# Order of the shared expert's down products and of the diagonal products in an MoE combine

**Trace summary.** How to read it: one execution, slowest core, us unless ns; L and a number is a source line. 1 busy time by engine, 2 the same in 40 slices (tenths; PEclk the granted TensorE clock), 3 DMA queues, 4 the chain that set the end, 5 groups by cost and what they waited for, 6 DMA issues and landing times.

```text
span 2299.2 us, 24921 instructions
## 1 busy us (share of the span) xinstructions
PE 2093.3 (91%) x9522; PEld 922.8 (40%) x9522; DVE 833.2 (36%) x1369; ACT 413.8 (18%) x802; POOL 217.9 (9%) x197
## 2 busy tenths in 40 slices
PE   5898889888999899998799999999798999999987
PEld 1344344533333344343344544445332333343433
DVE  1514653632111111112776868754431111111115
ACT  2102441111111111111221212211011111111121
POOL 0000000011111111110000001000021111111100
PEclk9899999889999999999999999999899999999998
DMA  9722651479999999997711111033499999999967
GB/s 355 255 82 80 213 184 51 167 310 408 402 407 415 419 410 369 403 406 270 251 40 37 55 36 36 0 124 147 190 387 396 410 406 400 416 401 376 411 272 277
DMA packets 153210, 613.70 MB, mean 267 GB/s; under 512 B 20395, under 2 KB 43043, under 8 KB 103556
## 3 DMA queue, kind: packets, MB, share of 16 engines
q1 hardware_dynamic: 126600, 545.01, 60.8%
q0 software_dynamic: 26496, 67.15, 7.5%
HBM read 586.76 MB, written 54.55 MB: 279 GB/s over the span
## 4 chain that ended last, share of the span: by engine, by line
PE 63%; DMA 17%; DVE 13%; issue 4%; ACT 2%; SPq 1%; DVEq 0%; POOL 0%; ACTq 0%; POOLq 0%; PEldq 0%
PE ps L1364 23%; DMA arena<-in_w_up 11%; PE ps L1383 10%; PE ps L924 5%; PE ps L1830 4%; PE ps L565 4%; PE ps L1641 3%; PE ps L1355 3%; PE ps L1905 3%; DMA modulation_rows<-in_w_up 2%; PE ps L407 2%; DVE arena L2025 2%; PE ps L1884 1%; PE ps L1628 1%; PE ps L549 1%
## 5 line engine op out<-in xcount | busy, mean ns | idle before, releaser
L1364 PE MATMUL ps<-arena 128*32 128x512 f32 (+2 forms) x2528 | 642.7, 612 | 42.2 <-DMA arena<-in_w_up 29.6
L1364 PEld LDWEIGHTS ps<-arena 128*32 128x32 f32 (+2 forms) x2528 | 210.7, 135 | 371.7 <-issue 369.2
L1383 PE MATMUL ps<-arena 128*32 128x512 f32 (+2 forms) x1696 | 334.1, 596 | 1.2 <-DVE arena L1493 1.2
L1487 DVE TENSOR_TENSOR arena<-arena,ps 128x256 f32<-128x256 f32 x92 | 56.4, 613 | 676.5 <-ACT arena L1433 676.5
L1364 PE MATMUL ps<-modulation_rows,arena 128*32 128x512 f32 (+2 forms) x864 | 245.4, 604 | 6.6 <-DMA arena<-in_w_up 6.5
L1531 POOL DMA_INDIRECT arena<-h_rows,arena x92 | 93.6, 1017 | 1254.4 <-PE ps L1355 641.7
L1383 PEld LDWEIGHTS ps<-arena 128*32 128x32 f32 (+2 forms) x1696 | 105.3, 129 | 164.6 <-issue 163.0
L1830 PE MATMUL ps<-features_major,arena 128*128 128x512 f32 x384 | 167.8, 593 | 1.6 <-DVE modulation_rows L1987 1.6
L1493 DVE COPY arena<-ps 128x512 f32<-128x512 f32 x92 | 63.7, 692 | 270.0 <-PE ps L1383 270.0
L1433 ACT ACTIVATE arena<-ps 128x256 f32<-128x256 f32 x92 | 35.4, 385 | 673.9 <-PE ps L1364 673.9
L1536 POOL DMA_INDIRECT expert_rows<-arena x92 | 96.7, 1052 | 351.4 <-DVE arena L1493 346.8
(11 more groups left out here) (315 smaller groups left out, 2055.2 us busy)
## 6 DMA issues: line engine op xcount, KB each, us to landing
arena<-in_w_down SPq DMA_DIRECT2D x128, 1024.0 KB, 14.3
arena<-in_w_gate SPq DMA_DIRECT2D x96, 1024.0 KB, 10.0
arena<-in_w_up SPq DMA_DIRECT2D x96, 1024.0 KB, 14.5
arena<-in_w_mod SPq DMA_DIRECT2D x24, 2048.0 KB, 9.8
modulation_rows<-in_w_gate SPq DMA_DIRECT2D x32, 1024.0 KB, 12.3
modulation_rows<-in_w_up SPq DMA_DIRECT2D x32, 1024.0 KB, 17.7
features_major<-expert_rows SPq DMA_DIRECT2D x44, 512.0 KB, 5.3
arena<-in_w_in_c SPq DMA_DIRECT2D x12, 1024.0 KB, 5.3
```

What stands on the lines that cost most here:

```text
L1364: mm = pe.matmul(ps[lo:hi, 2 + p, :].rearrange("p (h f) -> p h f", h=2), EXT[p][:, k, lo:hi], WGU[s][:, :, k, :], start=k == 0, stop=k == ...
L1383: mm = pe.matmul(ps[lo:hi, 5 + h, :], EAT[p][:, k, lo:hi], WD[s][:, k, h * 512:(h + 1) * 512], start=k == 0, stop=k == 1)
```

**Timings so far.**

| what | value |
|---|---|
| median time of 3 runs | 2295.61 us (2293.55 to 2305.05) |
| profiled execution: its own time | 2301.03 us |
| profiled execution: span | 2299.2 us |
| TensorE busy | 2093.3 us (91%) |
| VectorE busy | 833.2 us (36%) |
| ScalarE busy | 413.8 us (18%) |
| shared down products (L1628), all 64 | 592 ns median each |
| diagonal products (L1641), all 160 | 592 ns median each |

**Computes.**

```python
def expert_block(args):
    tok, wt, e = args
    xb = h[tok]
    a = jax.nn.silu(xb @ w_gate[e]) * (xb @ w_up[e])
    return (a @ w_down[e]) * wt[:, None].astype(h.dtype)
...
routed = jax.ops.segment_sum(out.reshape(n_slots, D), slot_tok, num_segments=T)
shared = (jax.nn.silu(h @ ws_gate) * (h @ ws_up)) @ ws_down
return shared + routed
...
x = x + g2 * moe(h2.reshape(B * L, D), *moe_p).reshape(B, L, D)
```

**Modification.** TensorE no longer waits for all twenty diagonal matrices ahead of the shared products. It forms the shared products of tiles 0 and 1, waits until banks 5 and 6 have been read out, forms those of tiles 2 and 3, and then waits for `moe_done`. Ahead of each tile's diagonal products it waits for that tile's five matrices. In the loop over extra passes TensorE now waits for each pass's read-out.

```diff
@@ pe_experts, over(i)
                         pe_turn_a(pe, l, n, p)
                         pe_down(pe, l, n, p, block, False)
+                        pe.wait_ge(sem(f"y_out_{l}"), n * 2 + 2)
             over_loop(pe, nov, over)
@@ pe_combine
-            pe.wait_ge(sem("score"), (l + 1) * (1 + NT * PK))
             pe.wait_ge(sem("ws_in"), 16 * (l + 2))
@@
             shared(0)
             shared(1)
+            pe.wait_ge(sem(f"y_out_{l}"), 2 * NP)
+            shared(2)
+            shared(3)
             pe.wait_ge(sem("moe_done"), l + 1)
             for m in range(NT):
-                if 1 <= m < NT - 1:
-                    shared(m + 1)
+                pe.wait_ge(sem("score"), l * (1 + NT * PK) + 1 + (m + 1) * PK)
                 for k in range(PK):
                     g = (l * NT + m) * TOP_K + k
                     pe.wait_ge(sem(f"cg{g % CG}"), g // CG * 16 + 16)
```

**Outcome.** About level: a run takes 0.27% more time than it did.

| | median us | runs | ratio to the kernel before (95% interval) |
|---|---|---|---|
| before | 2297.61 | 20 | |
| after | 2304.1 | 20 | 1.0027 (1.0016 to 1.0038) |

The change made the kernel slower by 0.27%; on 2297.6 us the ratio and its interval are 6.2 us (3.7 to 8.7). The profiled executions have almost the same span, 2299.2 before and 2299.5 after, so the two spans alone would tell nothing. What the change does is read from the stage in which it acts, in each layer from a common mark: the start of ScalarE's diagonal matrices, right behind the last expert pass. It is at 1049.69 and 2224.14 us before, at 1045.78 and 2220.59 after.

What follows compares the result with a forecast made beforehand. It took a loop of row fetches through six buffers, TensorE's diagonal products and VectorE's adds to set each combine's end; +1.5 us in layer 0 and about +1 in layer 1 sum to +2.5, so 2298 us, range 2292 to 2303.

Steps and rivals of the forecast that it cites:

- The direction and the small effect: Whole kernel: slower by 2.5 us, 2298 us; chance 0.94 of staying within 0.5%, 0.03 for each side beyond.
- The start of the products: Shared products in the combine: skipping the diagonal-matrix wait wins only 0.5 us, as down weights take 5.4 us to land.
- The delay of tile 0: Tile 0's diagonal products, behind all four pairs, begin 4.5 us later in layer 0 and 6.3 in layer 1.
- What the removed gaps give back: Between tiles, without pairs: a tile follows its predecessor after about 9.7 us instead of 12.0; two gaps give 4.6.
- The landing: Expert rows fetched in the combine: an estimated 4 to 5 us for a row to land.
- Which buffer frees which row: Six row buffers: a tile's third row goes into a buffer that the tile before frees at its end.
- The late waits: Row waits ahead of tile 3, 6.67 and 6.00 us, partly absorb the delay: layers end +1.5 and about +1 later.
- The prediction's strongest case for a gain: Combine: rows land well ahead, late waits vanish, TensorE runs through; some 6 us gained in layer 0, 4 in layer 1, 2286 us.

**Why the prediction was wrong in size.**

A row is here one load of 512 KB of expert rows, a pair the shared products of one tile (3.43 us of TensorE's time). Each layer's combine has four tiles; the mark is the start of ScalarE's diagonal matrices, right behind the last expert pass. Products are counted in entries of the trace, 20 for a tile's diagonal products and 8 for a pair.

**The direction and the small effect were right.** It said 2.5 us more than the 2295.6 then known, 2298 us, with a range to 2303. Measured were 2304.1 against 2297.6: 6.2 us by the ratio. Within 0.5%, as given the most chance, but above the range. Of the 6.1 us between 2298 and 2304.1, 2.0 are the base, which was the median of three runs and is 2297.6 over twenty; most of the rest is the effect, 6.2 us where 2.5 were forecast. On the base then known 6.2 us give 2301.8, inside the range; so the miss of the range is partly the base's, and the size of the effect was off by more than twice all the same.

**The start of the products: right.** It said that skipping the wait for the diagonal matrices wins only 0.5 us, since the shared down weights land 5.4 us after their issue. The products began 5.5 us (layer 0) and 5.2 us (layer 1) behind the mark instead of 6.0, so 0.5 and 0.8 were won. With the two pairs put back between the tiles and only the other changed waits kept, the kernel took 0.9994 of its time before (0.9978 to 1.001).

**The delay of tile 0: right.** It said that tile 0's diagonal products, with all four pairs ahead of them, start 4.5 us later in layer 0 and 6.3 in layer 1. Measured from the mark it was 4.4 and 5.8.

**What the removed gaps give back: this step failed.** In each layer two pairs no longer stand between tiles. The prediction took a tile to follow the one before after about 9.7 us instead of 12.0, with rows that land within 4 to 5 us, and so 4.6 us back for two gaps. Measured from tile 0 to 1 and from 1 to 2 were 10.7 and 13.6 us in layer 0 and 10.4 and 13.8 in layer 1, 24.3 and 24.2 for the two against 24.0 before: nothing back. (The sum itself took off one gap in layer 0, 2.3 us, and both in layer 1, 4.6.) Three things were mis-sized or missing.

- The landing. The estimate was 4 to 5 us. The rows that tile 1 waited for took 5.18 us from issue in layer 0 and 4.60 in layer 1, tile 2's first row 6.49 and 7.09, and tile 3's first row in layer 0 6.69.
- Which buffer frees which row. Only the third row of a tile was followed. With six buffers and eight rows to a tile, the first row of tile 2 goes where tile 1's third row was. From the release of that buffer to the start of tile 2, the old order had tile 1's last two rows and a pair, 3.44 + 3.43 = 6.9 us of work, as long as the row takes. The new order has 3.4 us. The pair stood just where a transfer needed to be hidden.
- The clock, which the sum left out. The view by stretches of the changed kernel in layer 0, two waits of TensorE, each with the products behind it (us, PE busy, PEld, DVE, ACT, POOL, granted clock, DMA share, GB/s):

```profile
1086.60:1089.70 3.10, 0.00 (x0) 0.00 (x0) 2.99 (x5) 0.20 (x1) 0.00 (x0) 0.96 1.03 423
1089.75:1094.80 5.05, 5.05 (x8) 2.25 (x9) 4.98 (x4) 0.00 (x0) 0.00 (x0) 0.69 0.83 321
...
1100.10:1103.50 3.40, 0.01 (x1) 0.00 (x0) 3.20 (x5) 0.20 (x1) 0.00 (x0) 0.94 0.93 375
1103.54:1113.90 10.36, 10.29 (x20) 4.33 (x20) 6.22 (x5) 1.15 (x2) 0.00 (x0) 0.86 0.81 295
```

The kernel before, at its one wait of that kind in layer 0:

```profile
1099.70:1102.95 3.25, 0.00 (x0) 0.00 (x0) 3.11 (x5) 0.20 (x1) 0.00 (x0) 1.00 1.00 402
1103.00:1111.80 8.80, 8.80 (x20) 3.69 (x20) 6.32 (x5) 1.15 (x2) 0.00 (x0) 1.00 0.88 329
```

After 3.1 us without work the granted clock is 0.69 in the next stretch, and eight products take 5.2 us instead of 3.6; after 3.4 us it is 0.86, and twenty take 10.3 instead of 8.6. That is 1.6 + 1.7 = 3.3 us in layer 0, where the kernel before, at full clock, lost 0.3 behind its wait. In layer 1 the kernel before lost 2.0 us (a tile took 10.56) and the changed one 1.7 (10.26). It is not a cost of this order alone: with the old order put back, tile 3 of layer 0 took 10.53 us too, behind a wait of the same kind, and the time stayed that of the kernel before. The Trainium skill, page "TensorE: Matmul & The Clock Gate", section "HAM oscillation — how this bites in real kernels", describes such a loop, in which a wait for DMA lets TensorE's clock drop and the work behind it starts slow. The two waits of the changed kernel agree with it; the wait of 3.3 us in the kernel before, with full clock behind it, shows that the drop does not follow every wait.

**The late waits: half right.** It said that the waits for rows ahead of tile 3, which both layers have before (6.67 and 6.00 us), would absorb part of the delay, and that with the gaps' gain the layers would end +1.5 and +1 us later. In layer 1 they absorbed 2.5 us (13.2 from tile 2 to tile 3 became 10.7), and the stage ended 3.8 us later; in layer 0 they absorbed nothing (12.2 became 13.7, with the slow clock in it), and the stage ended 5.9 us later.

**The prediction's strongest case for a gain** was that rows land well ahead of their use and TensorE runs through. It did not happen with six buffers, and it is just what happened with twelve: then the changed order took 0.9962 of the time before (0.9946 to 0.9978), 8.7 us less, with all 80 diagonal products of layer 1 in one run of 34.35 us.

**The main cause.** The combine fetches 32 rows in order through six buffers, and the time of a row's round trip, not TensorE's work, is what separates two tiles. With the shared products of tiles 2 and 3 left out altogether, 13.7 us of TensorE's work, the kernel took 0.9998 of its time before (0.9983 to 1.0012): work that stands between tiles is as good as free there. (In the traced execution 4.7 us of layer 0 went to a lower clock behind TensorE's waits, against 0.3 before. That is part of why so little was won; with these 4.4 us taken off, the two stages would still be at most 3.2 us shorter than before, not 13.7.) Work that stands ahead of tile 0 is not, for it keeps the first buffer occupied while all six are full. In layer 1 the fetches stood still for 11.3 us in one wait on TensorE, against 5.5 before (in layer 0 for 7.1 against 2.6), and moved 182 GB/s during tile 0's products against 320. So the change moved free work to where it is paid: the two pairs of each layer add 4.3 us (21.5 - 17.2) and 6.2 us (21.0 - 14.8) to the start of tile 0 over the kernel without them, 10.5 in all, and the two stages are 150.5 - 142.0 = 8.5 us longer. With twelve buffers the changed order shows no cost, 0.9962 of the time before against 0.9968 (0.9956 to 0.9981) for the old order with twelve, which settles that the buffers are the link.

What stays open is the part of the clock in the 6.2 us. It falls behind some waits in each of the six kernels traced, and no run here separated it from them. Nor was the order tried with one pair moved, or with seven to eleven buffers.

**What to carry to other kernels.**

Where an engine eats what a ring of buffers delivers, ask of each piece of its other work whether it stands where the ring waits, or where the ring fills: between two tiles it covers a transfer and may be free, ahead of the first it stops the fetches as soon as the ring is full. Take the round trip of a buffer from the place of its release, row by row: release, issue, landing, use; one row that is one step late sets the tile. A second look belongs to the depth of the ring: here doubling it gained more (7.4 us) than any order, and left no difference between the orders that these runs show.

**What the runs showed of the hardware that was not expected.**

One fetch of 512 KB takes longer the more of them are under way, yet the sum gains. With six buffers the median from issue to landing was 5.6 and 5.1 us for the two groups of buffers (four and two of the six) in layer 0 before; with twelve it was 9.6 and 9.9 us, and the rate rose to between 403 and 425 GB/s in nearly every slice (the old order with twelve). And idle stretches of TensorE of 3.1 to 4.5 us were followed by a stretch at 0.69 to 0.86 of the clock, while one of 3.3 us (the wait ahead of tile 3 of layer 0 before, 1099.7 to 1103.0) was followed by full clock: waits of nearly the same length cost 0.3 us in one place and 1.7 in another. Shorter ones do not settle it either: behind 2.2 us of waiting, with the two pairs left out, eight products took 5.37 us where 3.60 is the full clock's time.
